# Own tokens first, key product later, and the sgu-and-value weights in five pieces taken one by one

## What was changed

The frame of x comes as two inputs: `x_own`, the last 132 tokens, in four loads, and `x_prev`, the 124 before them, in one load behind the query weights. The first query block is loaded in two halves and the next two singly. The key product moves behind the u products and reads `h`; the norm of the previous tokens is computed apart. The svv weights are loaded, rounded and subtracted in five pieces of 1,024 columns (three units before), all subtractions on VectorE, and the svv products run with the weight tile k outermost, each waiting for its own piece. The query norm runs ahead of branch A on VectorE. Less the semaphores, the names and the lines for `down`, which keep their work:

```diff
-Z_K, Z_Q, Z_U, Z_A, Z_GA, Z_GC, Z_GB, Z_OUT, Z_UP = 0, 1, 5, 9, 21, 37, 53, 69, 77
+Z_Q, Z_U, Z_K, Z_A, Z_GA, Z_GC, Z_GB, Z_OUT, Z_UP = 0, 4, 8, 9, 21, 37, 53, 69, 77
...
-STREAM = [("kq", i) for i in range(3)] + [("u", i) for i in range(2)] + [("a", i) for i in range(6)]
+STREAM = [("q", 0), ("q", 1), ("u", 0), ("u", 1), ("k", 0)] + [("a", i) for i in range(6)]
...
-POOL_SPLITS = [0]
+SVV_PIECES = 5
...
-        xt = sb("xt", [P, KD, FRAME])
+        xo = sb("xo", [P, KD, WA])
+        xp = sb("xp", [P, KD, TP])
...
-        xg = ring[:, RING - 1, :].rearrange("p (k t) -> p k t", k=KD)
+        xg = ring[:, RING - 1, 0:KD * WA].rearrange("p (k t) -> p k t", k=KD)
...
-        x_sq = short(KD * FRAME).rearrange("p (k t) -> p k t", k=KD)
+        x_sq = short(KD * WA).rearrange("p (k t) -> p k t", k=KD)
+        xp_sq = probs[:, 0:KD * TP].rearrange("p (k t) -> p k t", k=KD)
...
+            if stage == "svv":
+                return split_done, min(2 * i + 2, SVV_PIECES)
+            if stage == "down":
+                return split_done, SVV_PIECES + i + 1
+            return z_done, LAST_Z[n] + 1
...
+        def piece(i):
+
+            at = i % 2 * BLOCK
+            return slice(i * BLOCK, (i + 1) * BLOCK), ring[:, UNIT["svv", i // 2] % RING, at:at + BLOCK]
...
+                if stage == "k":
+                    dst, src = slot[:, 0:BLOCK], w_kq[0]
                 elif stage == "svv":
-                    dst, src = slot[:, 0:unit_width(n)], w_svv[:, i * 2 * BLOCK:i * 2 * BLOCK + unit_width(n)]
+                    for j in range(2 * i, min(2 * i + 2, SVV_PIECES)):
+                        cols, at = piece(j)
+                        sp.dma_start(at, w_svv[:, cols]).then_inc(svv_in[j], 16)
+                    return
...
             def load_x(n):
-                sp.dma_start(xt[:, 2 * n:2 * n + 2, :], x[:, 2 * n:2 * n + 2, :]).then_inc(x_in[n], 16)
+                sp.dma_start(xo[:, 2 * n:2 * n + 2, :], x_own[n]).then_inc(x_in[n], 16)
+
+            def load_q(j, first, past, done):
+                at = j % 2 * BLOCK
+                sp.dma_start(ring[:, j // 2, at + first:at + past], w_kq[1 + j][:, first:past]).then_inc(done, 16)
 
             load_x(0)
             sp.dma_start(const_sb[:, 0:C_HEADS], const[:, 0:C_HEADS]).then_inc(const_in, 16)
-            sp.dma_start(ring[:, 0, 0:BLOCK], w_kq[0]).then_inc(k_in, 16)
-            for n in range(1, 4):
-                load_x(n)
-            sp.dma_start(ring[:, 0, BLOCK:2 * BLOCK], w_kq[1]).then_inc(unit_in[0], 16)
-            load(1)
+            load_q(0, 0, BLOCK // 2, first_in[0])
+            load_x(1)
+            load_x(2)
+            load_q(0, BLOCK // 2, BLOCK, first_in[1])
+            load_x(3)
+            load_q(1, 0, BLOCK, unit_in[0])
+            load_q(2, 0, BLOCK, first_in[2])
+            load_q(3, 0, BLOCK, unit_in[1])
+            sp.dma_start(xp[:, :, :], x_prev).then_inc(xp_in, 16)
+            load(2)
             sp.dma_start(const_sb[:, C_HEADS:N_CONST], const[:, C_HEADS:N_CONST]).then_inc(heads_in, 16)
-            for n in range(2, len(STREAM)):
+            for n in range(3, len(STREAM)):
                 load(n)
...
-            def split_unit(n):
-
-                part = split_slot(n)
-                pool.wait_ge(split_hi_done, split_index(n) + 1)
-                pool.tensor_tensor(split_lo[:, part], ring[:, n % RING, :], split_hi[:, part].bitcast(F32),
-                                   ALU.subtract).then_inc(pool_split, 1)
-                pool.wait_ge(*split_wait(split_index(n)))
-
-            split_unit(UNIT["svv", 0])
...
-            act.activation(rms_x[:, :], bank(5, FRAME), ACT.Sqrt, bias=eps[:, :], scale=1.0 / D).then_inc(x_rooted, 1)
+            act.activation(rms_x[:, TP:FRAME], bank(5, WA), ACT.Sqrt, bias=eps[:, :], scale=1.0 / D).then_inc(x_rooted, 1)
...
-            add_bias(Z_K, k_raw, k_sq)
-            act.wait_ge(h_ready, KD)
-            act.activation(h_hi, h[:, :, :], ACT.Copy).then_inc(h_split, 1)
-            for j in range(4):
-                add_bias(Z_Q + j, q_raw[:, j * W:(j + 1) * W], q_sq[:, j * W:(j + 1) * W])
-            act.wait_ge(qk_summed, 1)
-            act.activation(rms_k, bank(4, FRAME), ACT.Sqrt, bias=eps[:, :], scale=1.0 / HD).then_inc(qk_rooted, 1)
+            def bias_q(j):
+                rows_q = q_raw[:, j * W:(j + 1) * W]
+                act.wait_ge(*read_of(Z_Q + j))
+                act.activation(q_sq[:, j * W:(j + 1) * W], rows_q, ACT.Square,
+                               bias=bias(Z_Q, j)).then_inc(q_squared, 1)
+                act.activation(rows_q, rows_q, ACT.Identity, bias=bias(Z_Q, j)).then_inc(q_biased, 1)
+
+            bias_q(0)
+            act.wait_ge(xp_in, 16)
+            act.activation(xp_sq, xp[:, :, :], ACT.Square).then_inc(x_squared, 1)
+            for j in range(1, 4):
+                bias_q(j)
+            act.wait_ge(q_summed, 1)
+            act.activation(rms_q.rearrange("p (a b) -> p a b", a=2), psum[:, 6:8, 0:2 * W], ACT.Sqrt,
+                           bias=eps[:, :], scale=1.0 / HD).then_inc(q_rooted, 1)
+            act.wait_ge(x_summed, 2)
+            act.activation(rms_x[:, 0:TP], bank(5, TP), ACT.Sqrt, bias=eps[:, :], scale=1.0 / D).then_inc(x_rooted, 1)
             for g in range(SG):
                 read(Z_U + g, u[:, g, :], ACT.Gelu_apprx_tanh, BIAS_OF[Z_U] + g)
+            act.wait_ge(h_ready, KD)
+            act.wait_ge(hp_ready, KD)
+            act.activation(h_hi, h[:, :, :], ACT.Copy).then_inc(h_split, 1)
+            act.wait_ge(z_done, Z_K + 1)
+            act.activation(k_sq, bank(Z_K % 4, FRAME), ACT.Square, bias=bias(Z_K, 0)).then_inc(k_squared, 1)
+            read(Z_K, k_raw, ACT.Identity, BIAS_OF[Z_K], FRAME)
             for j in range(KB):
                 read(Z_A + 3 * j, a_c[:, j, :], ACT.Identity, BIAS_OF[Z_A] + 3 * j, WA)
...
-                    act.wait_ge(qk_summed, 2)
-                    act.activation(rms_q.rearrange("p (a b) -> p a b", a=2), psum[:, 6:8, 0:2 * W], ACT.Sqrt,
-                                   bias=eps[:, :], scale=1.0 / HD).then_inc(qk_rooted, 1)
-                if j == KB - 2:
-                    for i in range(SVV_UNITS):
-                        split_unit(UNIT["svv", i])
+                    act.wait_ge(k_summed, 1)
+                    act.activation(rms_k, bank(4, FRAME), ACT.Sqrt, bias=eps[:, :], scale=1.0 / HD).then_inc(k_rooted, 1)
+            for i in range(SVV_PIECES):
+                cols, at = piece(i)
+                act.wait_ge(svv_in[i], 16)
+                act.activation(split_hi[:, cols], at, ACT.Copy).then_inc(split_hi_done, 1)
...
+            def split_piece(i):
+
+                cols, at = piece(i)
+                dve.wait_ge(split_hi_done, i + 1)
+                dve.tensor_tensor(split_lo[:, cols], at, split_hi[:, cols].bitcast(F32), ALU.subtract).then_inc(split_done, 1)
...
+            dve.reciprocal(rs_x[:, TP:FRAME], rms_x[:, TP:FRAME]).then_inc(x_scale, 1)
             dve.wait_ge(x_scale, 1)
 
 
...
                 dve.tensor_tensor(dst, bank(z % 4, width), rs_x[:, FRAME - width:FRAME], ALU.mult).then_inc(dve_read, 1)
 
-            scale_product(Z_K, k_raw, FRAME)
             scale_product(Z_Q, q_raw[:, 0:W])
             dve.wait_ge(x_gained, KD)
             for k in range(KD):
-                dve.tensor_tensor(h[:, k, :], xg[:, k, :], rs_x[:, :], ALU.mult).then_inc(h_ready, 1)
+                dve.tensor_tensor(h[:, k, TP:FRAME], xg[:, k, :], rs_x[:, TP:FRAME], ALU.mult).then_inc(h_ready, 1)
             for j in range(1, 4):
                 scale_product(Z_Q + j, q_raw[:, j * W:(j + 1) * W])
-            dve.wait_ge(h_split, 1)
-            dve.wait_ge(h_ready, KD)
-            dve.tensor_tensor(h_lo, h[:, :, :], h_hi.bitcast(F32), ALU.subtract).then_inc(h_split, 1)
-
-
-            dve.wait_ge(qk_rooted, 1)
...
+            dve.wait_ge(x_squared, 5)
+            for k in range(1, KD):
+                if k > 1:
+                    dve.wait_ge(x_added, KD + k - 2)
+                dve.tensor_tensor(xp_sq[:, 0, :], xp_sq[:, 0, :], xp_sq[:, k, :], ALU.add).then_inc(x_added, 1)
+            dve.wait_ge(x_rooted, 2)
+            dve.reciprocal(rs_x[:, 0:TP], rms_x[:, 0:TP]).then_inc(x_scale, 1)
+            dve.wait_ge(x_scale, 2)
+            for k in range(KD):
+                dve.scalar_tensor_tensor(out=h[:, k, 0:TP], in0=xp[:, k, :], scalar=col(C_MIX + k), in1=rs_x[:, 0:TP],
+                                         op0=ALU.mult, op1=ALU.mult).then_inc(hp_ready, 1)
+
+            def norm_k():
+
+                dve.wait_ge(k_rooted, 1)
...
+            dve.wait_ge(made, 6)
+            for j in range(4):
+                norm_q(j)
+            dve.wait_ge(h_split, 1)
+            dve.wait_ge(h_ready, KD)
+            dve.wait_ge(hp_ready, KD)
+            dve.tensor_tensor(h_lo, h[:, :, :], h_hi.bitcast(F32), ALU.subtract).then_inc(h_split, 1)
             for j in range(KB):
+                if j == KB - 1:
```

(199 more changed lines are left out.)

6 lines of the change are left out of this document (1 added, 5 removed).

## The program it belongs to

```python
def hybrid_layer(x, ...):
    h = rmsnorm(x, mix_norm_g)
    z = h @ w_in + b_in
    a_b, a_c, a_h, q, k, v, s_u, s_v, gate = jnp.split(z, SPLIT_POINTS, axis=-1)
    y_a = a_b * causal_dwconv(a_c * a_h, conv_a_w)
    y_b = sliding_window_attention(q, k, v, q_gain, k_gain, sink)   # window of 128, RMSNorm of q and k per head
    y_c = spatial_gating(gelu(s_u), gelu(s_v), ...)                 # gelu(u) * mix over 128 positions of rmsnorm(gelu(v))
    proj = einsum('bsnc,ncd->bsnd', stack([y_a, y_b, y_c]), w_branch)
    merged = sum(sigmoid(gate) * proj)
    x = x + merged @ w_out
    up = causal_dwconv(rmsnorm(x, ffn_norm_g) @ w_up, conv_f_w)
    g, val = jnp.split(up, 2, axis=-1)
    return x + (silu(g) * val) @ w_down
```

## The kernel as it stood

| quantity | value |
|---|---|
| time, median of 3 runs | 275.75 us (275.01 to 276.0) |
| the profiled execution: its time, its span | 275.83 us, 273.5 us on core 7 |
| spans of the eight cores | 270.1 to 273.5 us |
| busy: TensorE, VectorE, ScalarE, GpSimd | 94%, 57%, 29%, 4% of the span |
| DMA, whole span | 74.95 MB, mean 274 GB/s |
| DMA, 6 to 8 and 8 to 10 us | 127 and 103 GB/s, engines 0.92 and 0.90 busy |
| DMA, 16 to 24 us | 314 GB/s, engines 0.99 busy |
| granted clock, core 7: 54 to 56, 56 to 58, 58 to 60 us | 0.96, 0.50, 0.69 |
| mean granted clock, cores 0 to 7 | 1.000, 1.000, 0.999, 0.998, 1.000, 0.994, 1.000, 0.994 |

### Its profile

The page is one execution under the profiler, slowest core; times in us unless marked ns, Lnnn a source line. Parts: engine busy times, 40 slices in busy tenths (PEclk is TensorE's granted clock), DMA queues, the critical chain, the costliest instruction groups (busy, mean ns, idle before and its releaser), DMA issues.

```text
span 273.3 us, 5092 instructions; the slowest of 8 cores (270.1 to 273.5 us)
## 1 busy us (share of the span) xinstructions
PE 257.9 (94%) x2052; PEld 248.4 (91%) x2052; DVE 155.7 (57%) x392; ACT 80.0 (29%) x137; POOL 11.6 (4%) x25
## 2 busy tenths in 40 slices
PE   0699999889999999999999999999999999999994
PEld 0499999889999999899999999999999999999992
DVE  0647426394213761142123248888888888888883
ACT  1327530531410442111111164341234133214310
POOL 1000000511200000000000210000000000000000
PEclk9999999979999999999999999999999999999999
DMA  6999999899987698778999999999999999993002
GB/s 118 350 308 324 315 345 317 278 302 346 300 246 247 192 277 243 252 232 273 296 320 325 335 320 325 309 316 337 323 327 340 322 293 338 330 329 144 0 0 77
DMA packets 18438, 74.95 MB, mean 274 GB/s; under 512 B 1392, under 2 KB 1648, under 8 KB 18160
## 3 DMA queue, kind: packets, MB, share of 16 engines
q1 hardware_dynamic: 18416, 74.64, 85.4%
HBM read 74.11 MB, written 0.52 MB: 273 GB/s over the span
## 4 chain that ended last, share of the span: by engine, by line
PE 82%; DMA 11%; DVE 3%; POOL 2%; ACT 1%; issue 1%; SPq 0%; DVEq 0%; POOLq 0%
PE psum L776 63%; PE psum L921 10%; DMA ring<-in_w_svv 8%; PE psum L828 6%; DMA ring<-in_w_kq 3%; POOL split_lo L384 2%; PE psum L858 1%; DVE split_lo L531 1%; ACT split_hi L424 1%; DVE scratch L763 0%; PE psum L842 0%; PE psum L870 0%; PE psum L788 0%; DVE scratch L596 0%; DVE scratch L595 0%
## 5 line engine op out<-in xcount | busy, mean ns | idle before, releaser
L776 PEld LDWEIGHTS psum<-scratch,ring 128*128 128x128 f32 x704 | 81.9, 190 | 1.7
L776 PE MATMUL psum<-scratch,ring 128*128 128x130 f32 x704 | 82.2, 274 | 0.0
L776 PE MATMUL psum<-h,ring 128*128 128x130 f32 (+1 forms) x640 | 76.0, 275 | 0.3 <-issue 0.3
L776 PEld LDWEIGHTS psum<-h,ring 128*128 128x128 f32 x640 | 73.8, 191 | 0.5 <-issue 0.4
L531 DVE TENSOR_TENSOR split_lo<-ring,split_hi 128x2048 fp32r<-128x2048 f32 (+1 forms) x13 | 29.2, 2256 | 4.5 <-ACT split_hi L424 4.5
L424 ACT ACTIVATE split_hi<-ring 128x2048 fp32r<-128x2048 f32 (+1 forms) x14 | 25.6, 1838 | 5.6 <-DMA ring<-in_w_svv 5.6
L430 ACT ACTIVATE scratch<-psum,const_sb 128x130 f32<-128x130 f32 x24 | 8.7, 368 | 53.9 <-PE psum L776 53.9
L701 DVE TENSOR_TENSOR scratch<-psum,scratch 128x130 f32<-128x130 f32 x16 | 4.7, 294 | 31.7 <-PE psum L776 31.3
L776 PE MATMUL psum<-ring 128*128 128x130 f32 (+1 forms) x80 | 13.7, 338 | 9.5 <-DMA ring<-in_w_kq 9.5
L514 ACT ACTIVATE parts_hi<-scratch 128x128 fp32r<-128x128 f32 x22 | 6.8, 310 | 52.4 <-DVE scratch L755 52.4
L776 PEld LDWEIGHTS psum<-ring 128*128 128x128 f32 x80 | 12.2, 215 | 10.7 <-DMA ring<-in_w_kq 9.5
(11 more groups left out here) (125 smaller groups left out, 258.8 us busy)
## 6 DMA issues: line engine op xcount, KB each, us to landing
ring<-in_w_up SPq DMA_DIRECT2D x22, 1024.0 KB, 11.2
ring<-in_w_down SPq DMA_DIRECT2D x11, 1024.0 KB, 12.6
ring<-in_w_a SPq DMA_DIRECT2D x6, 1024.0 KB, 18.3
ring<-in_w_ga SPq DMA_DIRECT2D x8, 768.0 KB, 19.8
ring<-in_w_gc SPq DMA_DIRECT2D x8, 768.0 KB, 6.0
ring<-in_w_gb SPq DMA_DIRECT2D x8, 768.0 KB, 5.3
ring<-in_w_out SPq DMA_DIRECT2D x4, 1024.0 KB, 8.4
ring<-in_w_u SPq DMA_DIRECT2D x2, 1024.0 KB, 15.4
```

The costliest lines, as they stand in the source:

```text
L776: mm = pe.matmul(bank(z % 4, width), ring[:, n % RING, at + k * P:at + (k + 1) * P], moving[:, k, first:first + width], start=k == 0, stop ...
```

## Forecast, written ahead of the run

TensorE, busy 94% of the span, was taken to bound the kernel; u, sums, key, branch A and sgu-and-value, together 48.8 us from 21.3, end near 70.1 for 71.62, 1.5 us less: 274.3 us, range 271.5 to 277.0.

## Timing with the edit

The kernel now needs 1.2% less time.

The changed kernel is faster: the ratio of its time to the time before is 0.988, with a 95% interval of 0.9832 to 0.9928. Before took 276.0 us (median of 7, 275.01 to 277.1); after took 272.68, 273.5 and 273.62 us.

What follows compares the result with a forecast made beforehand.

Steps and rivals of the forecast that it cites:

- The 1.93 us wait ahead of the stage goes, and the half clock behind it: Sgu-and-value products: the wait at 55.76 us goes, and 96 products take about 14.6 us for 15.86.
- The query products start near 7 us and end near 18: Kernel start: query products, whose first came at 8.00 us before, start near 7 us and end near 18.
- The first u unit lands near 21.3 us, and TensorE waits some 3 us: Ahead of the u products: 0.65 MB less before it lands the unit 2 us earlier; TensorE waits some 3 us.
- Half the clock behind the u wait: U products: 4 us wait, 1.5 us from halved clock, mixing 1 us later; about 277.3 us; slower by over 0.5% 0.18.
- The key product takes about 3.4 us: Key product, moved behind the u products: 256 columns take about 3.4 us, from 0.114 us per 130 columns.
- The sum: the stage ends near 70.1 us for 71.62: End of sgu-and-value stage: u through sgu-and-value total 48.8 us, ending near 70.1, 1.5 us less; later stages just shift.

## Looking back

### Why the prediction came out as it did

**The main cause.** The gain comes from the sgu-and-value stage, whose products no longer wait for rounded weights. With that part of the change alone the kernel took 272.54 us where before took 276.91, a ratio of 0.9855 (0.9804 to 0.9906); the whole change has 0.988 (0.9832 to 0.9928). The front alone (own tokens first, key product later) has 0.9941 (0.9912 to 0.997), a small gain that does not add to the other. The middle one of the eight core spans says so more sharply, as a median over executions: 272.0 us before, 269.15 with the sgu-and-value part alone, 271.7 with the front alone, 270.35 with both. So on top of the sgu-and-value part the front cost 1.2 us.

**The clock is part of it.** In 19 executions of the kernel before, 37 of 152 cores had a mean granted clock of 0.994 or less, which is what a stretch of about 3 us at half the clock leaves, and one of them was the slowest core in 14 executions. With the sgu-and-value part alone it was none of 32, and with the front alone 5 of 80.

**What in that part.** Two things. The sgu-and-value weights came in three units, each rounded on ScalarE and then subtracted, the first on GpSimd and the others on VectorE. First, GpSimd needed 4.5 to 4.7 us to subtract the first unit where VectorE needs 2.29 for one of that size, and it held VectorE up meanwhile. The timeline of core 0 of the kernel before:

```profile
50.41 4.70 POOL L384 TENSOR_TENSOR split_lo<-ring,split_hi 128x2048 fp32r<-128x2048 f32 x1 [48.54 <-ACT split_hi L424]
50.63 4.50 DVE L590 SCALAR_TENSOR_TENSOR q_halo<-scratch,q_scale 128x2 f32<-128x2 f32 x1
```

VectorE's instruction on two columns takes 0.22 us elsewhere. The Trainium skill, page "SBUF — State Buffer", section "Who interferes with whom", says that a VectorE instruction with two inputs in SBUF contends with a GpSimd instruction that reads SBUF, and that the later one is blocked in full. This trace agrees: 4.50 us, ending with GpSimd's. On six cores of the kernel before, TensorE waited 0.6 to 0.9 us for the second unit, VectorE's; on the two slowest, 5 and 7, it waited only for GpSimd's own. Second, the loop asked for the second unit after nine products. With the subtraction moved to VectorE alone the ratio was 0.9946 (0.9909 to 0.9983), and TensorE waited 1.2 to 2.1 us on six cores, mostly for the second unit; with the weight tile outermost as well it was 0.9842 (0.9779 to 0.9904). Two more things in that part, five pieces for three units and the rounding moved behind the last reading of branch A, were left out there and not needed for the gain. The order of the loops without the move to VectorE was not tried.

**Step by step.**

- *The 1.93 us wait ahead of the stage goes, and the half clock behind it.* Right: no core waits there any more, and the stage takes 14.08 us for 15.86; 14.6 had been forecast.
- *The query products start near 7 us and end near 18.* They ran from 7.43 to 16.66 us: the end was 1.3 us early. The prediction gives no working for the 18; the own tokens were there by 9.6 us on that core, where the last of x had landed at 11.55 us before.
- *The first u unit lands near 21.3 us, and TensorE waits some 3 us.* The mechanism was right, the landing 2 us off: 19.3 us, a wait of 2.66 us on the slowest core and 0.3 to 1.7 on the others. The prediction took 2 us off the landing of one core, and that core was a late one: over the eight cores the first u unit landed at 20.7 to 23.3 us before, 22.1 in the middle, and at 18.9 to 19.8 after, 19.4 in the middle. So 1.2 of the 4 us are the choice of the core, and 2.7 the change on the middle core. What the last 0.7 us are stays open. The rate between 6 and 10 us, 115 GB/s on that core before and 241 or more on every core after, does not settle it: core 1 of before moved 320 GB/s and had its unit only at 22.9 us.
- *Half the clock behind the u wait*, named as the strongest way to the slower side, came on one core of eight in a profile of the changed kernel: u products at a granted clock of 0.69 and 0.50, and 1.65 us lost. It did not turn the result, as that core still ended the stage 2.0 us ahead of the slowest core before, and the mixing products did not wait. But it bears on the time: in seven executions of the changed kernel 6 of 56 cores had a mean clock of 0.994 or less, and in five of the seven such a core was the slowest. Where the clock fell is seen for one of these cores alone, the profiled one. With the first u unit loaded ahead of the previous tokens (and these squared later on ScalarE) it was 1 of 32, and the middle core's span fell from 270.35 to 269.53 us. The 277.3 us named for this way is also mis-added: 274.3 with 1 us more of wait, 1.5 of clock and 1 of mixing is 277.8. The Trainium skill, page "TensorE: Matmul & The Clock Gate", section "HAM oscillation — how this bites in real kernels", describes a kernel whose clock falls back at its waits for transfers; this trace shows one such fall, from 1.00 between 18 and 20 us to 0.50 between 22 and 24, behind the wait that ended at 19.32.
- *The key product takes about 3.4 us.* About 3.7: the row that holds it and 48 instructions of branch A took 9.08 us, less 48 x 0.112 (the next 144 took 16.16). By the prediction's own 0.114 us for 130 columns it comes to 3.6.
- *The sum: the stage ends near 70.1 us for 71.62.* It ended at 69.62 on the slowest core, and later stages only shifted, as forecast. What missed is the size: 1.5 us were forecast, the two profiled spans differ by 2.0, the medians by 2.5 (276.0 and 273.5), and the timed ratio of 0.988 is 3.3 us of 276.0. The mis-sized terms are the stage (14.6 for 14.08), the start of u (21.3 for 19.3) and, on the other side, the u products (7.3 us, but 1.65 more on that core) and a wait of 0.39 us for ScalarE's reading of u ahead of the key product, which the sum left out. That the end came within 0.5 us is partly luck: u started 2.0 us early, and from there to the end of the stage took 50.3 us for 48.8. And the sum was drawn for one core. On four other cores of before the products waited twice in the stage, 1.6 to 2.6 us in all, so that the stage ended at 70.2 us on the middle core before and at 68.3 after: a gain of 1.9 us that hardly depends on which core is last.

### What to carry to other kernels

When operands are prepared in parts, look at when the loop first asks for each part: with the part's index outermost, three large parts gave the gain that five small ones did. A wait that ends at GpSimd may hide a second one, since VectorE can stand still beside it; follow both engines through it. An earlier start upstream can be lost again where transfers feed the products right behind it: here the front won at the first product and waited again at the u products. And look at the middle core as well as the slowest: the time of one kernel hangs on whichever core lost its clock, while the middle span told kernels apart that the ratio could not.

### What the runs showed of the hardware that was not expected

One core of each pair (0 and 1, 2 and 3, and so on) had slow transfers at the start, and not the same one in every kernel. Between 6 and 10 us, with the DMA engines 0.78 to 0.91 busy, cores 0, 2, 4 and 7 of the kernel before moved 128, 180, 160 and 115 GB/s, and their neighbours 320 to 360. In the three other kernels with the old loads of x, the slower core of a pair moved 120 to 307 GB/s and its neighbour 302 to 368. In the three with the new loads (own tokens first, in smaller loads, query weights in halves), it moved 212 to 264 GB/s and its neighbour 301 to 351. Which of the new loads does it was not tried.

The length of a wait alone did not decide whether the clock fell. Before, waits of 1.91 and 1.93 us on cores 5 and 7 were followed by a granted clock of 0.50, and one of 1.97 us on core 1 by 1.00. With the front alone a wait of 2.34 us on core 7 was followed by 1.00, with the whole change one of 2.66 us on core 2 by 0.50.
